# Stick-breaking attention by pairs of heads, with the first pair begun inside the input product

## The diff under test

The function becomes a class. Scores and values are issued for a pair of heads, with the matmuls of the two heads next to each other (their operands or results lie in different halves of the 128 rows); the pair's scores carry one semaphore step, as do its values. Suffixes stay one by one, two in a row, ahead of the next pair's scores. The scores of the first pair go between parts 18 and 19 of the input product; their softplus comes ahead of the copy of the last piece on the scalar engine, and their break ahead of the LRU's last split on the vector engine. The tensor engine now waits for the copy of the values only after the second pair's scores. Output parts go between pairs: 0; 1 and 2; 3; 4 and 5; then 6 and 7 as before. The number of matmuls and of elementwise operations is the same.

```diff
-def stick_breaking(k, block, dead, q, key, v, minus, shut, tri, out, lru_ready):
...
+class Stick:
...
+    PARTS_AT = {1: [0], 2: [1, 2], 3: [3], 4: [4, 5]}
+    SPLIT_AT = {0: 3, 1: 4, 2: 6, 3: 8, 4: 10}
...
+        self.keys_copied = k.product_copied.after(8)
+        self.values_copied = k.product_copied.after(10)
...
+    def scores(self, pe, pair):
+        W = self.W
+        for h in (2 * pair, 2 * pair + 1):
             if h >= 3:
...
+                pe.wait_ge(*self.closed.after(h - 2))
+        for a, b, key, q in ((0, S, slice(0, P), slice(0, S)), (S, W, slice(P, S), slice(P, S))):
+            for h in (2 * pair, 2 * pair + 1):
+                r = self.rows(h)
+                ins = pe.matmul(self.bank(h)[:, a:b], self.key[r, pair, key], self.q[r, pair, q], start=a == 0, stop=True,
+                                skip_group_check=True)
+        ins.then_inc(self.scored.sem, 1)
...
+    def values(self, pe, pair):
+        W = self.W
+        if pair >= 1:
+            pe.wait_ge(*self.lower.after(pair))
+        pe.wait_ge(*self.weighed.after(2 * pair + 2))
+        for s, a, b in ((0, 0, S), (1, S, W)):
+            for h in (2 * pair, 2 * pair + 1):
+                ins = pe.matmul(self.mixed(pair)[self.rows(h), P * s:S], self.v[:, s, HD * h:HD * h + HD],
+                                self.wt[:, h % 2, a:b], start=s == 0, stop=s == 1, skip_group_check=True)
+        ins.then_inc(self.mixed_made.sem, 1)
...
+    def soften(self, act, h):
+        act.wait_ge(*self.scored.after(h // 2 + 1))
+        if h >= 2:
+            act.wait_ge(*self.broken.after(h - 1))
+        log_sigmoid_parts(self.k, act, None, None, self.bank(h)[:, 0:self.W], self.la[:, h % 2, :], 0)\
+            .then_inc(self.softened.sem, 1)
+    def weigh(self, act, h):
+        act.wait_ge(*self.closed.after(h + 1))
+        if h >= 2:
+            act.wait_ge(*self.mixed_made.after(h // 2))
+        act.activation(self.wt[:, h % 2, :], self.lw[:, h % 2, :], ACT.Exp).then_inc(self.weighed.sem, 1)
...
+    def tensor(self, pe, m):
+        k = self.k
+        if m == 18:
+            pe.wait_ge(*self.keys_copied)
+            self.scores(pe, 0)
+    def scalar(self, act, m):
+        if m == 20:
+            self.soften(act, 0)
+            self.soften(act, 1)
+    def vector(self, dve, m):
+        if m == 20:
+            dve.wait_ge(*self.k.pool_b.after(1))
+            self.break_part(dve, 0)
+            self.break_part(dve, 1)
+    def attend(self, block, out, lru_ready):
+        k, pairs = self.k, self.H // 2
+        @block.tensor
+        def _(pe):
+            for i in range(1, pairs + 2):
+                if i <= pairs:
+                    self.suffix(pe, 2 * i - 2)
+                    self.suffix(pe, 2 * i - 1)
+                if i < pairs:
+                    self.scores(pe, i)
+                if i == 1:
+                    pe.wait_ge(*self.values_copied)
+                else:
+                    self.values(pe, i - 2)
+                for m in self.PARTS_AT.get(i, ()):
+                    if m == 0:
+                        pe.wait_ge(*lru_ready)
+                    elif m == 4:
+                        pe.wait_ge(*self.lower.after(2))
+                    out.part(pe, m)
+            pe.wait_ge(*self.lower.after(4))
+            out.last_parts(pe)
+        @block.scalar
+        def _(act):
+            k.split_hi(act, out.n0 + self.SPLIT_AT[0])
+            for i in range(1, pairs + 2):
+                if i <= pairs:
+                    self.weigh(act, 2 * i - 2)
+                    if i < pairs:
+                        self.soften(act, 2 * i)
+                    self.weigh(act, 2 * i - 1)
+                    if i < pairs:
+                        self.soften(act, 2 * i + 1)
+                if i >= 2:
+                    act.wait_ge(*self.mixed_made.after(i - 1))
+                    act.activation(k.act_hi[:, NH + i - 2], self.mixed(i - 2), ACT.Copy).then_inc(self.upper.sem, 1)
+                if i in self.SPLIT_AT:
+                    k.split_hi(act, out.n0 + self.SPLIT_AT[i])
+            k.split_hi(act, out.n0 + max(self.SPLIT_AT.values()))
+        @block.vector
+        def _(dve):
+            for i in range(1, pairs + 2):
+                if i <= pairs:
+                    self.close(dve, 2 * i - 2)
+                    self.close(dve, 2 * i - 1)
+                if i - 1 in self.SPLIT_AT:
+                    k.split_lo(dve, out.n0 + self.SPLIT_AT[i - 1])
+                if i < pairs:
+                    self.break_part(dve, 2 * i)
+                    self.break_part(dve, 2 * i + 1)
+                if i >= 2:
+                    dve.wait_ge(*self.upper.after(i - 1))
+                    dve.tensor_tensor(k.act_lo[:, NH + i - 2], self.mixed(i - 2),
+                                      k.act_hi[:, NH + i - 2].bitcast(F32), ALU.subtract).then_inc(self.lower.sem, 1)
+            k.split_lo(dve, out.n0 + max(self.SPLIT_AT.values()))
+        k.pool_b.passed(1)
...
+        stick = Stick(k, lru.th[:].rearrange("p a b -> p (a b)"), qd, kd, vd, minus, shut, tri)
...
-                factors=[1.0, 1.0, HD ** -0.5, 1.0, 1.0], side=lru, finish_at=(13, 15))
+                factors=[1.0, 1.0, HD ** -0.5, 1.0, 1.0], side=Side(lru, stick), finish_at=(13, 15))
         out = OutProduct(k, "od_out", KD)
         ready = lru.end(block, (k.part_used, out.n0))
-        stick_breaking(k, block, lru.th[:].rearrange("p a b -> p (a b)"), qd, kd, vd, minus, shut, tri, out, ready)
+        stick.attend(block, out, ready)
```

More of the change, by code:

```diff
@@ L2059, in _ @@
                            pattern=[[-1, P]], channel_multiplier=1).then_inc(k.pool_b.sem, 1)
-def stick_breaking(k, block, dead, q, key, v, minus, shut, tri, out, lru_ready):
-    nc, ps = k.nc, k.ps
+class Stick:
     H = 8
     W = 3 * P
[L2071 to L2089, removed]
-            if h >= 3:
[L2091 to L2200, removed]
@@ new lines, with __init__ @@
+    PARTS_AT = {1: [0], 2: [1, 2], 3: [3], 4: [4, 5]}
+    SPLIT_AT = {0: 3, 1: 4, 2: 6, 3: 8, 4: 10}
+    def __init__(self, k, dead, q, key, v, minus, shut, tri):
+        self.k, self.q, self.key, self.v = k, q, key, v
+        self.minus, self.shut, self.tri = minus, shut, tri
+        self.la, self.lom, self.lw, self.wt = (buf[:, 0:2 * self.W].rearrange("p (n w) -> p n w", n=2)
+                                               for buf in (dead, k.xn[:, 0, :], k.xn[:, 1, :], k.scratch))
+        self.keys_copied = k.product_copied.after(8)
+        self.values_copied = k.product_copied.after(10)
+        self.scored, self.softened, self.broken = (Mark(k.nc, f"stick_{n}") for n in ("scored", "softened", "broken"))
+        self.summed, self.closed, self.weighed = (Mark(k.nc, f"stick_{n}") for n in ("summed", "closed", "weighed"))
+        self.mixed_made, self.upper, self.lower = (Mark(k.nc, f"stick_{n}") for n in ("mixed", "upper", "lower"))
@@ new lines, in bank, with mixed, rows @@
+    def bank(self, h):
+        return self.k.ps[:, 4 + h % 3, :]
+    def mixed(self, pair):
+        return self.k.ps[:, 7, S * (pair % 2):S * (pair % 2) + S]
+    def rows(self, h):
+        return slice(HD * (h % 2), HD * (h % 2) + HD)
+    def scores(self, pe, pair):
+        W = self.W
+        for h in (2 * pair, 2 * pair + 1):
+            if h >= 3:
+                pe.wait_ge(*self.closed.after(h - 2))
[5 more added lines that the diff above has]
+        ins.then_inc(self.scored.sem, 1)
@@ new lines, in suffix @@
+    def suffix(self, pe, h):
+        pe.wait_ge(*self.broken.after(h + 1))
+        W, b, x = self.W, self.bank(h), self.lom[:, h % 2, :]
+        pe.matmul(b[:, 0:S], self.tri[:], x[:, 0:S], start=False, stop=False, skip_group_check=True)
+        pe.matmul(b[:, P:S], self.k.ones[:, 0:P], x[:, S:W], start=False, stop=False, skip_group_check=True)
+        pe.matmul(b[:, S:W], self.tri[:], x[:, S:W], start=False, stop=True, skip_group_check=True)\
+          .then_inc(self.summed.sem, 1)
+    def values(self, pe, pair):
[8 more added lines that the diff above has]
+        ins.then_inc(self.mixed_made.sem, 1)
@@ new lines, in break_part @@
+    def break_part(self, dve, h):
+        k = self.k
+        dve.wait_ge(*self.softened.after(h + 1))
+        if h >= 2:
+            dve.wait_ge(*self.summed.after(h - 1))
+        x = self.lom[:, h % 2, :]
+        k.dve.done(dve, dve.scalar_tensor_tensor(out=x, in0=self.bank(h)[:, 0:self.W], scalar=0.0, in1=self.la[:, h % 2, :],
+                                                 op0=ALU.max, op1=ALU.add))
+        dve.tensor_tensor(x, x, self.minus[:], ALU.mult).then_inc(self.broken.sem, 1)
@@ new lines, in close @@
+    def close(self, dve, h):
+        dve.wait_ge(*self.summed.after(h + 1))
+        if h >= 2:
+            dve.wait_ge(*self.weighed.after(h - 1))
+        dve.tensor_tensor(self.lw[:, h % 2, :], self.bank(h)[:, 0:self.W], self.shut[:], ALU.add)\
+           .then_inc(self.closed.sem, 1)
+    def tensor(self, pe, m):
+        k = self.k
```

(2 more changed lines are left out.)

## What the kernel has to compute

```python
def stick_breaking_attention(q, k, v):
    ...
        z = jnp.einsum('bqhd,bkhd->bhqk', q[:, q0:q1], k[:, :q1]).astype(jnp.float32) * scale
        ...
        mask = kpos < qpos
        log_one_minus = jnp.where(mask, jax.nn.log_sigmoid(-z), 0.0)
        suffix = lax.cumsum(log_one_minus, axis=3, reverse=True) - log_one_minus
        log_w = jax.nn.log_sigmoid(z) + suffix
        w = jnp.where(mask, jnp.exp(log_w), 0.0)
        outs.append(jnp.einsum('bhqk,bkhd->bqhd', w.astype(v.dtype), v[:, :q1]))
    return jnp.concatenate(outs, axis=1).reshape(B, S, HALF)
...
            proj = x @ od_w_in[o]
            xr, gr, qd, kd, vd = split_cols(proj, [LRU_WIDTH, LRU_WIDTH, HALF, HALF, HALF])
            ...
            mix = jnp.concatenate([yc, yd], axis=-1) @ od_w_out[o]
```

## The kernel as it stood

| | before |
|---|---|
| median of 3 runs | 1735.48 us (1731.46 to 1737.72) |
| the profiled execution: time | 1739.28 us |
| the profiled execution: span | 1737.6 us |
| PE busy | 1652.5 us (95%) |
| DVE busy | 1126.3 us (65%) |
| ACT busy | 943.8 us (54%) |
| mean granted TensorE clock | 0.976 |

### Profiler output for the unedited kernel

One profiled execution on the slowest core, in us unless ns is written; L12 is line 12 of the kernel. 1 busy time (PEld: TensorE's weight loads), 2 busy tenths in 40 slices (PEclk: granted clock), 3 DMA queues, 4 the chain that ended last, 5 costly groups with the idle time before them and its releaser, 6 DMA issues.

```text
span 1737.6 us, 24634 instructions
## 1 busy us (share of the span) xinstructions
PE 1652.5 (95%) x8997; PEld 1388.2 (80%) x8997; DVE 1126.3 (65%) x1784; ACT 943.8 (54%) x1528; POOL 117.3 (7%) x172
## 2 busy tenths in 40 slices
PE   8998999989989998999999789999999998899998
PEld 7886888888668887888878568888888878578887
DVE  5955766677566557766667457666766663667665
ACT  5544655456555455555566555545645564665554
POOL 0601000000000000000003310000000000410000
PEclk9998999999999999999999899999999998999999
DMA  9332455573055464465664026555564674026552
GB/s 333 102 121 97 146 180 182 194 257 134 17 180 195 169 217 146 147 216 168 210 238 146 1 73 218 187 175 186 177 208 158 236 227 142 1 74 218 194 168 97
DMA packets 215699, 283.91 MB, mean 163 GB/s; under 512 B 8265, under 2 KB 151625, under 8 KB 215625
## 3 DMA queue, kind: packets, MB, share of 16 engines
q1 hardware_dynamic: 215624, 282.93, 48.6%
HBM read 281.81 MB, written 1.09 MB: 163 GB/s over the span
## 4 chain that ended last, share of the span: by engine, by line
PE 87%; DVE 7%; ACT 5%; issue 1%; POOL 1%; DMA 0%; ACTq 0%; SPq 0%; DVEq 0%
PE banks L939 28%; PE banks L940 14%; PE banks L718 12%; PE banks L719 12%; PE banks L720 12%; PE banks L1261 1%; DVE ring_lo L347 1%; PE banks L1294 1%; PE banks L1274 1%; ACT ring_hi L339 1%; PE banks L653 1%; PE banks L1622 1%; PE banks L2836 1%; ACT act_both L637 0%; DVE ffn_down_lo L1060 0%
## 5 line engine op out<-in xcount | busy, mean ns | idle before, releaser
L939 PE MATMUL banks<-act_both,ring_hi 128*128 128x512 f32 x2112 | 751.0, 396 | 3.5 <-DVE act_both L592 1.6
L940 PE MATMUL banks<-act_both,ring_lo 128*128 128x256 f32 x2112 | 592.1, 280 | 0.0
L939 PEld LDWEIGHTS banks<-act_both,ring_hi 128*128 128x128 f32 x2112 | 397.1, 188 | 101.5 <-issue 3.9
L940 PEld LDWEIGHTS banks<-act_both,ring_lo 128*128 128x128 f32 x2112 | 397.1, 188 | 5.0
L1055 DVE TENSOR_TENSOR ring_lo<-weight_slots,ring_hi 128x1024 fp32r<-128x1024 f32 x240 | 283.3, 1222 | 62.8 <-ACT ring_hi L1010 62.4
L347 DVE TENSOR_TENSOR ring_lo<-weight_slots,ring_hi 128x1024 fp32r<-128x1024 f32 (+4 forms) x150 | 182.1, 1227 | 95.0 <-ACT ring_hi L339 91.9
L1010 ACT ACTIVATE ring_hi<-weight_slots 128x1024 fp32r<-128x1024 f32 x240 | 239.2, 1044 | 1.4 <-DMA weight_slots<-in_ffn_w 1.4
L1024 ACT ACTIVATE normed<-banks 128x512 f32<-128x512 f32 x132 | 78.9, 598 | 286.5 <-PE banks L940 286.5
L718 PE MATMUL banks<-ffn_down_hi,ffn_hidden_hi 128*128 128x512 f32 x528 | 207.5, 393 | 0.3
L719 PE MATMUL banks<-ffn_down_lo,ffn_hidden_hi 128*128 128x512 f32 x528 | 206.8, 392 | 0.0
L720 PE MATMUL banks<-ffn_down_hi,ffn_hidden_lo 128*128 128x512 f32 x528 | 205.9, 390 | 0.0
(11 more groups left out here) (382 smaller groups left out, 1938.6 us busy)
## 6 DMA issues: line engine op xcount, KB each, us to landing
weight_slots<-in_ffn_w SPq DMA_DIRECT2D x44, 1024.0 KB, 6.8
weight_slots<-in_ffn_w_gate SPq DMA_DIRECT2D x44, 1024.0 KB, 5.4
weight_slots<-in_ffn_w_up SPq DMA_DIRECT2D x44, 1024.0 KB, 7.9
weight_slots<-in_ffn_w_down SPq DMA_DIRECT2D x88, 512.0 KB, 8.5
weight_slots<-in_ffn_w SPq DMA_DIRECT2D x44, 512.0 KB, 8.4
weight_slots<-in_ev_w_in SPq DMA_DIRECT2D x6, 2048.0 KB, 12.8
weight_slots<-in_od_w_in SPq DMA_DIRECT2D x5, 2048.0 KB, 9.9
weight_slots<-in_ab_w_in SPq DMA_DIRECT2D x4, 2048.0 KB, 11.0
```

What stands on the lines that cost most here:

```text
L939: pe.matmul(bank, k.hi(n)[:, q, :], k.act_both[:, q], start=q == 0, stop=False, skip_group_check=True)
L940: return pe.matmul(bank[:, 0:S], k.lo(n)[:, q, :], k.act_hi[:, q, :], start=False, stop=q == KD - 1, skip_group_check=True)
```

## Timing with the edit

New time over old: 0.9959, so close to no change.

The changed kernel took 1729.28 us (median of 17 runs, 1717.41 to 1732.29), the kernel before, run beside it, 1735.88 us (17 runs, 1730.64 to 1739.94): a ratio of 0.9959, 95% interval 0.9944 to 0.9974, or 6.6 us less.

What follows compares the result with a forecast made beforehand. The tensor engine was taken to set the pace, busy 47.5 us from 433.36 to 480.84 us. Terms 3 + 5.8 + 1.1 - 1.3 gave about 8.6 us less: 1727 us, 8 times in 10 between 1721.5 and 1733.

Steps and rivals of the forecast that it cites:

- overlap of neighbouring heads: Tensor engine, four pairs: neighbours in different array quarters overlap, saving 0.75 us per scores pair, 0.7 per values pair, about 5.8.
- opening: waits: Start of the stretch: early first-pair scores leave about 2.5 us of 4.1 us of tensor engine waits, saving 1.6.
- opening: clock: Behind the opening waits: clock averaging 0.61 for 5 us costs about 2 us; most of it goes, saving 1.5.
- short waits of before gone: Last heads: the waits of 0.9 and 0.2 us that stood there go, saving 1.1 us.
- new softplus waits: Second suffix of a pair waits for two softplus chains: estimated 1 us in second pair, 0.3 in fourth.
- The forecast's way to the other side: Values and scores do not overlap, serial chains leave some 3 us open, clock falls behind gaps: about 1742 us.

Runs made afterwards that it cites:

- the pair issued head by head: Changed kernel with all matmuls of one head first, then those of the other, in scores and values; 1724.74 us (6 runs), 0.9946 of the kernel before.

## Looking back

### Why the prediction was right, and where its sum was off

Forecast were 1727 us, 8.6 us less, with a range of 1721.5 to 1733; measured were 1729.28 us, 6.6 us less, ratio 0.9959 (0.9944 to 0.9974). The main cause of the gain is that two heads standing next to each other on TensorE run their scores, and their values, in the time of one: 0.85 us for the scores of two where one took 0.84, 0.80 us for the values of two where one took 0.79, together 5.7 us. Next to it, 5.2 us by the profiles, stands the early start of the first pair; new waits and a slow clock at the end took 4.3 us back. With the heads put apart, and the early start kept, the kernel took 1736.58 us, the whole gain lost: of the 9.95 us that its stretch grew, 4.9 were the lost overlap, the rest mostly two stretches of low clock, one of which may be chance. With the early start taken back, and the pairs kept, it took 1732.59 us, about half of the gain lost. The forecast total came within 2 us in part by luck, as an opening that was under-sized and an end that was left out nearly cancel.

The ledger, from the profiles of the kernel before and the changed one, over the stretch between two instructions of unchanged code (73.00 us before, 64.87 after):

| term | forecast us | measured us | from |
|---|---|---|---|
| overlap of neighbouring heads | -5.8 | -5.7 | scores 0.93 + 6 x 0.84 before, 4 x 0.85 after; values 8 x 0.79, 4 x 0.80 |
| opening: waits | -1.6 | -2.8 | 0.48 + 1.17 + 2.94 before, 1.33 + 0.46 after |
| opening: clock | -1.5 | -2.4 | first suffix 1.72 before, 1.06 after; output part 0 4.70 and 2.96 |
| short waits of before gone | -1.1 | -1.0 | 0.16 + 0.88 |
| new softplus waits | +1.3 | +1.9 | 0.75 + 0.36 + 0.76 |
| closing wait | 0 | +0.9 | 1.94 for 1.08 |
| closing clock | 0 | +1.5 | 4.65 for 3.11 us, in this profile |
| sum | -8.7 | -7.6 | the forecast text rounds to 8.6; local span: -8.1, 0.5 not accounted for |

- **Overlap** (forecast from the LRU gates, whose pairs started 0.43 us apart, and from the opening scores of before): right in mechanism; that the size agrees is in part luck. A pair of scores took 0.85 us where one head took 0.84, a pair of values 0.80 where one took 0.79. The forecast counted four pairs of scores at 0.75 us saved and four of values at 0.7. But heads 0 and 1 had overlapped already in the kernel before (both in 0.93 us), so that the first pair of scores saved hardly anything (0.08 us in this ledger), the other three 0.83 each, and the four of values 0.78 each. The Trainium skill, TensorEngine Tiling (Array Packing), section Theoretical Speedup, gives up to 2x for a small dimension of 64 or less; the trace agrees, 2 x 0.84 / 0.85 is 1.98.
- **Opening**: right in kind, under-sized by 2.1 us together. With the first pair late, TensorE waited 4.02 us and the clock fell to 0.54 over six microseconds, and its stretch was 3.5 us longer, 5.0 us if the closing clock, which it kept, is set aside; in the changed kernel TensorE waits 1.33 and 0.46 us and the clock stays at 1.00. The forecast left out the 0.48 us wait ahead of the last input part, estimated 2.5 us of waits left where 1.79 were, counted the slow clock of before only from 440 us on, though the first suffix, from 438.41 us, was slow too (0.66 us), and allowed for a partial fall of the clock that did not come.
- **New waits for two softplus chains in a row**: foreseen with 1 and 0.3 us, in the second and fourth pair; measured 0.75 and 0.36 + 0.76, so the fourth pair's wait was under-sized by 0.8 us.
- **The step that failed is the end of the stretch.** The forecast's sum had no term for the wait ahead of the last output parts (1.08 us before), nor for a clock that falls behind it. The wait grew to 1.94 us, as a weight split of 1.2 us on the vector engine (started at 468.16 us) now stands ahead of the last pair's split (469.30); behind the wait the clock fell, and the first half of the last parts took 4.65 us in place of 3.11. With one output part moved under that split, and the weight split behind it, wait and slow stretch were both gone and the stretch was 3.4 us shorter (1726.20 us). So the change gave back 0.9 us at its end by its own order of work, and in the profiled execution another 1.5 us by the clock.
- **The forecast's way to the other side** (no overlap, gaps in each pair, the clock falling behind them, 1742 us) did not come, but the kernel with the heads apart showed half of it: 1736.58 us, with two stretches at half clock.

Left open: a clock that falls behind a short wait does not do so in each execution. The wait of 1.94 us was followed by a fall in the changed kernel's profile and in that of the pair issued head by head (4.60 us for the first half), and by none in those of the late pair and of the heads apart (3.11 us each). The closing clock's 1.5 us are therefore the price in that profile; how often a run pays it wasn't measured, that the wait causes it isn't shown, and so the ledger explains the stretch of two executions, and the 6.6 us of the medians only as far as others are like them. Nor was a kernel run with both the pairs and the early start taken back, which would show what the new order of the rest costs by itself.

### What to carry to other kernels

Where matmuls use half the rows or half the columns of TensorE's array, place those of two heads next to each other and check in the timeline that a pair takes the time of one: here 0.85 us for 0.84. Then look for what the freed time uncovers, above all the last wait ahead of the long matmuls that follow, and let a piece of independent work run under it; here that was worth 1.8 us for the wait, and in the profiled execution 1.6 us more by the clock. For changes of a few microseconds in a long program compare the span between two unchanged instructions around the edit, since whole times of one kernel spread by 15 us.

### What the runs showed of the hardware

- Matmuls on different halves of the array overlapped even where the program issued the matmuls of one head, long then short, ahead of those of the other: eight score instructions of 269 to 480 ns all started between 436.6 and 437.2 us, the four long ones of both heads by 436.9 us, ahead of any short one, and the pair took 0.86 us. The second head's long matmul would start only behind the first head's short one if starts kept the program's order, and the pair would have needed about 1.3 us (estimate: 0.53 us from a head's first long to its first short start, then 0.84 us for the other head). The Trainium skill, TensorE: Matmul & The Clock Gate, Part 3: Packing small matmuls — row/col tiling, says that matmuls start and end in program order; here the starts do not bear it out, and the measurement decides.
- Two heads overlapped in their values although both write into the same bank, in different halves of its rows: 0.80 us a pair.
- The time of the same program goes with its clock: 17 runs of the changed kernel took 1717.41 to 1732.29 us, with a mean granted clock of 0.984 in the fastest and 0.974 in the slowest.
